# Eight expert turns over one ring of 21 weight slots: the pair of 96-slot turns moved from sixth and seventh to fourth and fifth

### Which function is being tuned?

```python
def moe_swiglu(h, router_w, router_b, w_gate, w_up, w_down):
    logits = (ht @ router_w).astype(jnp.float32) + router_b.astype(jnp.float32)
    top_val, top_idx = lax.top_k(logits, TOP_K)            # TOP_K = 2
    gates = jax.nn.softmax(top_val, axis=-1)
    combine = jnp.sum(jax.nn.one_hot(top_idx, N_EXPERTS, dtype=jnp.float32) * gates[..., None], axis=1)
    out = jnp.zeros_like(ht)
    for e in range(N_EXPERTS):                             # 8
        out = out + combine[:, e:e + 1] * swiglu(ht, w_gate[e], w_up[e], w_down[e])
    return out
# w_gate, w_up: (8, 1024, 3584); w_down: (8, 3584, 1024), float32: 44 MB an expert
```

### What was edited?

One line. The fifth and sixth entries change places, so that the kinds by turn are half, three, half, three, three, half, three, half instead of half, three, half, three, half, three, three, half. The number of turns of each kind, the units loaded and the slots stay.

```diff
 RING = 14
 LATE = 7
 HALF = UNIT // 2
-KINDS = ("half", "three", "half", "three", "half", "three", "three", "half")
+KINDS = ("half", "three", "half", "three", "three", "half", "three", "half")
 SLOTS = {"full": 128, "three": 96, "half": 64}
```

### What does the profiler show before the change?

The page is one execution under the profiler, slowest core; times in us unless marked ns, Lnnn a source line. Parts: engine busy times, 40 slices in busy tenths (PEclk is TensorE's granted clock), DMA queues, the critical chain, the costliest instruction groups (busy, mean ns, idle before and its releaser), DMA issues.

```text
span 1268.4 us, 21501 instructions
## 1 busy us (share of the span) xinstructions
PE 1237.2 (98%) x9533; PEld 728.5 (57%) x9533; DVE 325.8 (26%) x545; ACT 265.2 (21%) x449; POOL 39.8 (3%) x72
## 2 busy tenths in 40 slices
PE   8999999998999999999999999999799999999997
PEld 8879999998888634344533443533244454445333
DVE  5976555556566400100010000010001000000100
ACT  6546444446334200000100100000000000000001
POOL 5500000001000000000000000000000000000000
PEclk9999999999999999999999999999999999999999
DMA  8389556553435899999999999999999999999994
GB/s 270 144 288 310 193 176 197 185 181 114 153 100 163 338 405 412 412 412 405 408 413 408 409 412 410 408 410 413 407 410 412 399 411 413 412 400 408 412 399 174
DMA packets 137612, 418.71 MB, mean 330 GB/s; under 512 B 9200, under 2 KB 48808, under 8 KB 125224
## 3 DMA queue, kind: packets, MB, share of 16 engines
q1 hardware_dynamic: 137288, 416.72, 85.3%
q10 hardware_dynamic: 224, 0.54, 0.2%
HBM read 416.19 MB, written 1.05 MB: 329 GB/s over the span
## 4 chain that ended last, share of the span: by engine, by line
PE 84%; DVE 5%; DMA 5%; SPq 3%; ACT 2%; issue 1%; DVEq 0%; ACTq 0%
PE bank L1501 22%; PE bank L1469 14%; PE bank L1671 12%; PE bank L1106 7%; PE bank L1108 7%; PE bank L1107 7%; PE bank L1601 6%; SPq L663 2%; DMA ring<-in_moe_w_up 2%; DMA ring<-in_moe_w_gate 1%; DMA ring<-in_moe_w_down 1%; DVE arena L550 1%; DVE wlo L580 1%; PE bank L1423 1%; PE bank L1649 1%
## 5 line engine op out<-in xcount | busy, mean ns | idle before, releaser
L1501 PE MATMUL bank<-ring,arena 128*32 128x256 f32 (+3 forms) x2592 | 259.9, 420 | 1.0 <-DMA ring<-in_moe_w_gate 0.9
L1501 PEld LDWEIGHTS bank<-ring,arena 128*32 128x32 f32 (+1 forms) x2592 | 111.8, 119 | 140.2 <-issue 101.9
L1106 PE MATMUL bank<-xhi,whi 128*128 128x256 f32 x608 | 174.1, 286 | 5.0 <-DVE wlo L580 2.4
L1469 PE MATMUL bank<-ring,arena 128*64 128x512 f32 (+1 forms) x864 | 171.2, 547 | 2.8 <-DMA ring<-in_moe_w_gate 1.5
L1107 PE MATMUL bank<-xlo,whi 128*128 128x256 f32 x608 | 171.9, 283 | 0.0
L1108 PE MATMUL bank<-xhi,wlo 128*128 128x256 f32 x608 | 171.9, 283 | 0.0
L580 DVE TENSOR_TENSOR wlo<-ring,whi 128x1024 fp32r<-128x1024 f32 x118 | 147.8, 1262 | 91.3 <-ACT whi L574 91.1
L574 ACT ACTIVATE whi<-ring 128x1024 fp32r<-128x1024 f32 x118 | 123.8, 1058 | 76.6 <-PE bank L1108 68.6
L1106 PEld LDWEIGHTS bank<-xhi,whi 128*128 128x128 f32 x608 | 116.4, 191 | 7.2 <-DVE wlo L580 3.2
L1469 PEld LDWEIGHTS bank<-ring,arena 128*64 128x64 f32 x864 | 60.1, 137 | 104.6 <-issue 90.9
L1107 PEld LDWEIGHTS bank<-xlo,whi 128*128 128x128 f32 x608 | 116.5, 192 | 0.4
(11 more groups left out here) (274 smaller groups left out, 1086.8 us busy)
## 6 DMA issues: line engine op xcount, KB each, us to landing
ring<-in_moe_w_gate SPq DMA_DIRECT2D x104, 1024.0 KB, 21.0
ring<-in_moe_w_up SPq DMA_DIRECT2D x88, 1024.0 KB, 18.8
late<-in_moe_w_down SPq DMA_DIRECT2D x80, 1024.0 KB, 18.1
ring<-in_moe_w_down SPq DMA_DIRECT2D x32, 1024.0 KB, 19.1
late<-in_moe_w_up SPq DMA_DIRECT2D x24, 1024.0 KB, 18.3
ring<-in_od_w_in SPq DMA_DIRECT2D x12, 1024.0 KB, 5.2
ring<-in_ffn_w_gate SPq DMA_DIRECT2D x11, 1024.0 KB, 7.7
ring<-in_ffn_w_up SPq DMA_DIRECT2D x11, 1024.0 KB, 6.2
```

The source lines that it names most:

```text
L1106: pe.matmul(dst, lhs[0], rhs[0], start=start, stop=False)
L1469: mm = pe.matmul(bank[b][64 * h:64 * h + 64, 0:w], xs[:, kk % 4, 64 * (kk // 4):64 * (kk // 4) + 64], view(MOE + u, k, p)[:, r, w * h:w * ...
L1501: mm = pe.matmul(bank[b + part][m * q:m * q + m, 0:c], lhs, view(MOE + u, k, p)[:, r, c * q:c * q + c], start=(kk == 0), stop=(kk == DT - 1))
```

### How fast was the old version?

| | before |
|---|---|
| median of 3 runs | 1269.02 us (1268.84 to 1270.67) |
| time of the profiled execution | 1270.44 us |
| its span | 1268.4 us |
| TensorE busy | 1237.2 us (98%) |
| HBM read | 416.19 MB, 329 GB/s over the span |
| `late<-in_moe_w_down`, issue to landing, median | 18.1 us |
| GB/s in the slices from the 15th to the 39th of 40 | 399 to 413 |

### Faster or slower?

The kernel needs nearly the same time, 0.34% less.

The change makes the kernel faster by about a third of a per cent: 1265.37 us median of 11 runs (1263.47 to 1267.01) against 1269.09 us median of 11 runs of the kernel before (1268.84 to 1272.41). The ratio is 0.9966 with a 95% interval of 0.9959 to 0.9974, so 3.3 to 5.2 us. The profiled execution of after took 1267.01 us, with a span of 1264.9 us; before it was 1270.44 and 1268.4 us.

A forecast was written before the change was run, and what follows sets the result against it. The prediction took the weight stream to set the end: stream over near 1247.5 us plus 11.8 us of matmuls, scatter and store, a span of about 1259.5 us; 1269.0 - 8.7 = 1260.3 us, range 1257.5 to 1264.5.

The forecast's parts named there:

- The wait of the fifth turn, put at 12 us: Fifth turn of before, a 64-slot one: finding too little in the ring, it takes 12 us longer than an undisturbed one.
- The stream does not stop in the pair, from a fuller ring: Two 96-slot turns in a row: DMA engines never stop; the opposite, 12 us or more stopped, would give about 1272 us.
- After the last unit's arrival, 11.8 us: End of after: the last unit's matmuls, the scatter and the store take 11.8 us, as before (1256.6 to 1268.4).
- The stream still ends near 1247.5 us: End of the weight loads in after: same bytes and no DMA stop, so they end near 1247.5 us.
- the forecast's own two ends: Span of after: about 1259.5 us set by the stream, about 1256.5 us by TensorE alone without the 12 us.
- A range from 11.6 to 4.5 us below before: Whole kernel after: forecast range 1257.5 to 1264.5 us; chances 0.89 faster, 0.07 within 0.2%, 0.04 slower.

### Why was the prediction wrong?

The forecast was 1260.3 us, 8.7 us less, in a range from 1257.5 to 1264.5; measured are 1265.37 us, 3.7 us less. The direction was right, and so was the mechanism: a stall of TensorE that goes away, and an end that passes from TensorE to the stream of weights. One term of the sum, the time at which the last unit has landed, was 3.6 us too early. "Turns" below is the time from the first matmul of the experts to the end of the span.

- **Main cause of the outcome.** A 64-slot turn needs less time of TensorE (80 us) than its loads take (107 us) and so drains the ring of loaded units; a 96-slot turn (122 us) fills it. Before, the 64-slot turn in fifth place emptied the ring and TensorE lost 12.0 us there. The stream went on meanwhile, and its last unit had been there for about 5.5 us when TensorE came to it. With the pair of 96-slot turns ahead of that drain the 12.0 us come back (105.6 to 93.5 us between the same two marks), and the last turn, with one 96-slot turn ahead of it instead of two, runs dry and gives 7.0 us back (84.3 to 91.2 us). The kernel has gone from an end set by TensorE to one set by the stream. Adding 3.6 us of matmuls to the last turn shows it: +3.5 us in the turns of before, 0.0 us in those of after. So does taking 2 MB from the last turn's loads: -0.2 us in before, -5.4 us in after.
- **The wait of the fifth turn, put at 12 us: right.** It was 12.0 us, and all of it came back.
- **The stream does not stop in the pair, from a fuller ring: right.** It moved 409 GB/s there, as elsewhere.
- **After the last unit's arrival, 11.8 us: right.** It is 11.7 us.
- **"The stream still ends near 1247.5 us": this is the step that failed.** It came from bytes over the full rate (1247) and from the last issue plus the median time to landing, 18.1 us (1248.5). The last unit of before had landed only at 1251.2 us, and its trace had this before the change: the last load took 20.9 us. The two ways are wrong for different reasons. The bytes run ahead of the landings: a unit landed every 2.5 us to the very end, while the rate in windows of 2 us fell to 307, 213, 145 and 14 GB/s, as most of the last units had been moved before they were complete. And the time to landing grows along the last six loads, 13.6, 13.6, 15.5, 17.3, 19.1 and 20.9 us, as the last five are issued 0.6 to 0.7 us apart and land 2.5 us apart; a median over all loads of the kind says nothing of the last one. In after, with its turns begun 2.1 us later, the unit landed at 1253.2 us, which is again 1251.1 us. So the last turn had to wait for 7.0 us where the forecast's own two ends, 1259.5 us with the stream and 1256.5 us without it, leave 3. With 5.6 us to be had in place of 8.7, the sum would have been 1263.4 us.
- **Why the bytes run ahead: in part argued.** The share in which the DMA engines were busy fell with the rate (0.76, 0.52, 0.37, 0.04), and units kept their pace.
- **The last 1.9 us, and the range.** In the traces the turns got 5.6 us shorter, and the medians 3.7 us. The length of the turns is not what varies: in a second trace of each kernel it was 830.6 and 836.0 us, against 830.4 and 836.0 in the first. What varies is a stretch near 330 us, ahead of the turns, in which TensorE's clock is granted at half. It cost 0.0, 0.0, 1.7 and 1.7 us in the four traces with the order of before and 1.7, 1.7, 1.7 and 3.4 us in the four with that of after, and with this taken off the turns begin within 1 us of each other in all eight. Why it is longer in one execution than in another stays open, and so does whether the order has a part in it. When both kernels were run again they were 5.6 us apart (1264.57 and 1270.21 us), but another set of the same kernel before, on the same chip, had 1268.51 us, which makes it 3.9. A range from 11.6 to 4.5 us below before had its middle too low by the missed landing, and no room for a spread of 1.9 us on top.

### What carries over to other kernels?

When two streams of work take turns at being the limit, a stall that is removed is worth only the slack that the other one has at the end: read where the last load is complete and where it is first used, and take no more than the gap. Read that landing from the last load itself, its issue and its own time to landing, and not from bytes over the mean rate or from the median time of its kind: here the two were 4.2 and 2.7 us early, and a third of the forecast gain was not there to be had. To see which of the two sets the end, add a few microseconds of harmless work to one and take some from the other, each less than the gap: each of the two numbers then comes out as about the whole amount or as nothing.

### What did the runs show of the hardware?

Before the change, a stream of 1 MB loads on one queue landed a unit every 2.5 us up to its last unit, at 1251.2 us, while the rate of moved bytes had been falling since 1244 us (307, 213, 145 and 14 GB/s in windows of 2 us); the last load took 20.9 us from issue to landing where the median of its kind was 18.1 us.

Ahead of the turns there is a stretch near 330 us in which TensorE's clock is granted at half, 1.2 of 2.4 GHz, and its length varies from run to run in the same code. Windows of before (stretch, us, busy PE, PEld, DVE, ACT, POOL, granted clock, DMA share, GB/s):

```profile
330.00:332.00 2.00, 2.00 (x13) 1.75 (x14) 0.57 (x2) 0.29 (x1) 0.00 (x0) 0.83 0.00 0
332.00:334.00 2.00, 2.00 (x6) 1.54 (x5) 0.00 (x0) 0.00 (x0) 0.00 (x0) 0.50 0.00 0
334.00:336.00 2.00, 2.00 (x10) 1.57 (x9) 0.00 (x0) 0.30 (x2) 0.00 (x0) 0.81 0.00 0
```

and of after:

```profile
330.00:332.00 2.00, 2.00 (x12) 2.00 (x11) 0.00 (x0) 0.00 (x0) 0.00 (x0) 0.51 0.01 2
332.00:334.00 2.00, 2.00 (x8) 1.71 (x8) 0.56 (x2) 0.29 (x1) 0.00 (x0) 0.50 0.00 0
334.00:336.00 2.00, 2.00 (x6) 1.61 (x5) 0.00 (x0) 0.00 (x0) 0.00 (x0) 0.50 0.00 0
336.00:338.00 2.00, 2.00 (x9) 1.52 (x9) 0.00 (x0) 0.20 (x1) 0.00 (x0) 0.78 0.00 0
```

The loss is the sum of window times one less the granted clock: 1.7 us before and 3.4 us in after. The 1.7 us between them are most of the 2.1 us by which the turns began later there. TensorE was busy through the stretch in both. Just ahead of it stand 32 matmuls of only 2 columns each (of before, and alike in the other seven traces, from about 327 us on):

```profile
327.36 3.63 PE L1268 MATMUL bank<-headmean,normed 128*128 128x2 f32 x32
```

In six of the eight traces the clock fell between 330 and 332 us, while these matmuls ran or within 1 us behind them. In the other two, those of before with the eight matmuls and with the 2 MB less, the windows from 290 to 345 us had a granted clock of 1.00 behind the same 32 matmuls, and the turns began at 431.3 and 431.1 us. That the small matmuls bring the clock down is therefore not shown. The Trainium skill, on the page "TensorE: Matmul & The Clock Gate", section "Part 1: The HAM clock gate", says of the start of a kernel that the number of matmuls at the low clock is run-variable in one and the same kernel. The stretch here lies in the middle of one, and the traces show it to vary there too. Why it is longer in one execution than in another was not looked into. In the turns the clock was granted at 1.00, also where TensorE waited for loads: in the fifth turn of before (91.46 of 100 us busy) and in the last of after (86.44 of 95 us) waits of 0.3 to 0.8 us between groups of matmuls did not bring it down.
